# Later places for each stage's first instructions in the merged order of a hybrid decoder layer

### What is the reference?

```python
xn = rmsnorm(x, norm_mix)
z = xn @ w_in                                    # one projection for both mixers and the gates
o_a = gated linear attention(z);  o_b = window attention with sinks(z)
merged = sigmoid(gate_a) * (o_a @ w_branch_a) + sigmoid(gate_b) * (o_b @ w_branch_b)
h = x + merged @ w_out
# experts, on rmsnorm(h, norm_ffn)
q = (xt @ w_q).reshape(n, PEER_HEADS, 2, PEER_HALF)
s1, s2 = q[:, :, 0] @ keys1, q[:, :, 1] @ keys2  # 128 scores each; top 16 of each, then of the pairs
idx, g = top 16 experts of each head, their softmax
ub = jnp.take(u, ib, axis=0)
act = jax.nn.gelu(jnp.einsum('pd,ped->pe', xb, ub), approximate=False)
vb = jnp.take(v, ib, axis=0)
out = jnp.einsum('pe,ped->pd', gb * act, vb)
y = rmsnorm(h + out, norm_final)
```

### What does the change do?

A constant of 12 planned us, `LANDING`, is added to the place of every stage from the first projection after feed 1 on. The shifts add up: projection 2 stands 12 us later in the plan, its mix phases 24, feed 2 36, projection 3 48, its mix phases 60, the sample mixer 72 and feed 3 84. Within a stage all places move together. Slots have places of their own, computed from the first scores of feed 1 (unchanged) and the gaps, which are worked out from the places of feeds 2 and 3.

```diff
+LANDING = 12.0
...
-        place = feed_at[1][0] + (feed_us(1) + 6.0) * feed_at[1][1]
+        place = feed_at[1][0] + (feed_us(1) + 6.0) * feed_at[1][1] + LANDING
         for g in range(2, FEEDS):
             stretch = (1.05, 1.25)[g - 2]
             spans.append(Span(GROUP_TILES * (g - 1), GROUP_TILES, spans[-1], place, stretch))
-            place = spans[-1].end() + 8.0
+            place = spans[-1].end() + 8.0 + LANDING
             for t in MIX_PHASES[g - 1]:
                 mix_at[t] = (place, stretch)
                 place += MIX_US * stretch
             if g == FEEDS - 1:
-                sample_at = (place + 16.0, stretch)
-                place += 16.0 + SAMPLE_US * stretch
-            feed_at[g] = (place + (4.0 if kept(g) else 10.0), stretch)
-            place = feed_at[g][0] + (feed_us(g) + 6.0) * stretch
+                sample_at = (place + 16.0 + LANDING, stretch)
+                place += 16.0 + LANDING + SAMPLE_US * stretch
+            feed_at[g] = (place + (4.0 if kept(g) else 10.0) + LANDING, stretch)
+            place = feed_at[g][0] + (feed_us(g) + 6.0) * stretch + LANDING
```

### What does the profiler show before the change?

How to read it: one execution, slowest core, us unless ns; L and a number is a source line. 1 busy time by engine, 2 the same in 40 slices (tenths; PEclk the granted TensorE clock), 3 DMA queues, 4 the chain that set the end, 5 groups by cost and what they waited for, 6 DMA issues and landing times.

```text
span 3998.2 us, 40003 instructions
## 1 busy us (share of the span) xinstructions
PE 3003.1 (75%) x14004; PEld 1658.6 (41%) x14004; DVE 2397.8 (60%) x6205; ACT 763.3 (19%) x1700; POOL 2357.7 (59%) x2188
## 2 busy tenths in 40 slices
PE   8998678699677798789856657688955565565667
PEld 7987567588333455467723213345400000000111
DVE  3343877666787555566668556546566666665540
ACT  5473301333233001232213101001100000000000
POOL 0000345355677655566667657566677777777775
PEclk9999789899787899899978767888978877777999
DMA  3536699899999999999999999999999999999999
GB/s 143 197 110 213 210 394 367 294 409 408 361 373 337 395 406 361 354 391 412 413 365 364 363 330 372 392 407 412 403 410 409 409 405 407 409 407 370 399 409 351
DMA packets 435040, 1433.66 MB, mean 359 GB/s; under 512 B 50712, under 2 KB 120152, under 8 KB 414472
## 3 DMA queue, kind: packets, MB, share of 16 engines
q0 software_dynamic: 313344, 1140.99, 73.5%
q1 hardware_dynamic: 121496, 290.12, 19.7%
HBM read 1375.69 MB, written 56.43 MB: 358 GB/s over the span
## 4 chain that ended last, share of the span: by engine, by line
PE 32%; DMA 24%; POOL 23%; issue 10%; DVE 7%; ACT 3%; SPq 1%; POOLq 0%; DVEq 0%; ACTq 0%; PEldq 0%
DMA e_v_rows<-in_v,e_expT 17%; POOL e_v_rows L1967 12%; POOL e_u_rows L1957 11%; PE e_o_ps L2262 7%; PE O L1866 5%; PE X L1831 4%; DVE e_u_rows L2178 2%; DMA jb_w<-in_w_big 2%; PE X L1848 2%; PE X L919 1%; PE X L921 1%; PE X L920 1%; PE e_o_ps L919 1%; DVE jb_wl L873 1%; PE e_o_ps L920 1%
## 5 line engine op out<-in xcount | busy, mean ns | idle before, releaser
L1957 POOL DMA_INDIRECT e_u_rows<-in_u,e_expert x1024 | 1128.1, 1102 | 1030.2 <-DVE e_expert L2107 404.8
L2262 PE MATMUL e_o_ps<-e_v_rows,e_zw 128*32 128x512 f32 x4352 | 1215.5, 747 | 593.2 <-DMA e_v_rows<-in_v,e_expT 580.8
L2178 DVE CUSTOM_DVE_ANT_0 e_u_rows<-e_u_rows,e_xn 128x1024 f32<-128x1024 f32 x1088 | 1326.4, 1220 | 544.6 <-DMA e_u_rows<-in_u,e_expert 419.1
L1967 POOL DMA_INDIRECT e_v_rows<-in_v,e_expT x1088 | 1165.2, 1071 | 573.4 <-PE e_o_ps L2262 288.5
L2262 PEld LDWEIGHTS e_o_ps<-e_v_rows,e_zw 128*32 128x32 f32 x4352 | 204.3, 123 | 1478.2 <-DMA e_v_rows<-in_v,e_expT 1145.5
L1831 PE MATMUL X<-m_hold,f_ring 128*128 128x384 f32 (+1 forms) x768 | 236.2, 466 | 35.7 <-DMA f_ring<-in_w_feed 30.1
L873 DVE TENSOR_TENSOR jb_wl<-jb_w,jb_wh 128x512 fp32r<-128x512 f32 (+1 forms) x200 | 132.0, 689 | 173.6 <-ACT jb_wh L789 173.3
L1866 PE MATMUL O<-m_hold,f_ring 128*128 128x384 f32 (+1 forms) x768 | 231.3, 456 | 0.7 <-issue 0.7
L1831 PEld LDWEIGHTS X<-m_hold,f_ring 128*128 128x128 f32 x768 | 147.8, 196 | 129.0 <-issue 31.3
L1866 PEld LDWEIGHTS O<-m_hold,f_ring 128*128 128x128 f32 x768 | 144.4, 193 | 76.9 <-issue 10.8
L789 ACT ACTIVATE jb_wh<-jb_w 128x512 fp32r<-128x512 f32 (+1 forms) x200 | 120.5, 628 | 154.5 <-DMA jb_w<-in_w_big 56.2
(11 more groups left out here) (341 smaller groups left out, 4514.1 us busy)
## 6 DMA issues: line engine op xcount, KB each, us to landing
f_ring<-in_w_feed SPq DMA_DIRECT2D x60, 1024.0 KB
jb_w<-in_w_big SPq DMA_DIRECT2D x48, 1024.0 KB, 8.4
ja_w<-in_w_big SPq DMA_DIRECT2D x24, 1024.0 KB, 5.0
a_ring<-in_w_feed SPq DMA_DIRECT2D x20, 1024.0 KB
e_v_rows<-in_v,e_expT POOLq DMA_INDIRECT x1088, 9.2
e_u_rows<-in_u,e_expert POOLq DMA_INDIRECT x1024, 9.9
z_feat<-jb_stage SPq DMA_DIRECT2D x64, 192.0 KB
e_sc<-scores SPq DMA_DIRECT2D x36, 256.0 KB, 6.7
```

The source lines that it names most:

```text
L1957: pool.indirect_dma_start(u_ring[:, count % U_RING, :], None, u_dram, bass.IndirectOffsetOnAxis(ap=index, axis=0)).then_inc(u_got[count % ...
L1967: pool.indirect_dma_start(v_ring[:, count % V_RING, :], None, v_dram, bass.IndirectOffsetOnAxis(ap=expT[:, t % 2, n:n + 1], axis=0)).then_ ...
L2178: dve.tensor_tensor_reduce(u_ring[:, count % U_RING, :], u_ring[:, count % U_RING, :], xn[t % 2][:, :], 1.0, 0.0, ALU.mult, ALU.add, dots[ ...
L2262: last = pe.matmul(o_ps[32 * j:32 * (j + 1), cols], zw[:, part % 2, j, hot_col:hot_col + 32], v_ring[:, (first + j) % V_RING, cols], start ...
```

### How long did it take before?

| | |
|---|---|
| time of 3 runs | median 3999.02 us (3984.54 to 4001.76) |
| span of the profiled execution | 3998.2 us |
| its instructions | 40003 |
| TensorE (PE) busy | 3003.1 us, 75% |
| VectorE (DVE) busy | 2397.8 us, 60% |
| GpSimd (POOL) busy | 2357.7 us, 59% |
| ScalarE (ACT) busy | 763.3 us, 19% |
| moved by DMA | 1433.66 MB, mean 359 GB/s |
| of which row gathers (software queue) | 1140.99 MB |

### Faster or slower?

Run time went up by 0.62%.

The changed kernel takes 4020.06 us (median of 12 runs, 4011.94 to 4034.14), the kernel before 4001.48 us beside it. The ratio is 1.0062, with a 95% interval from 1.0046 to 1.0079: slower by some 25 us, 18 to 32 by the interval. It is not the ratio of the two medians, which lie 18.6 us apart, near the interval's lower end. The profiled execution has a span of 4020.7 us against 3998.2, the same 1433.66 MB and 40001 instructions against 40003.

A forecast was written before the change was run, and what follows sets the result against it. The prediction took the DMA engines to bound the kernel over nearly all of the time that the change touches. It summed 3999 + 18 (gap) - 7 (boundaries) = 4010 us, between 3978 and 4036 us.

The forecast's parts named there:

- Only time in which the queues run empty can be won or lost: From 500 us on, DMA share stays near 1.0 and the same bytes move, so only empty-queue time counts.
- The gap costs about 18 us net: Feed 2's queries, before slot 352: gap grows from 14 to about 50 us; 32 us of transfers minus 14 us lost.
- The boundaries give 7 us: All stage boundaries: expert stream no longer stands behind a stage's first, still waiting instruction; 7 us won in all.
- The dip near 2375 us: Stretch before feed 3, share 0.86 and 309 GB/s, some 8 us short of full, counted among the boundaries.
- Feed 3 has some 90 us of slack and keeps about half: Ahead of feed 3: no gap there; the plan's some 90 us of slack is about half kept.
- its likeliest class, within 0.5%: Whole kernel: time within 0.5% of before, chance 0.46, against 0.34 for slower and 0.2 for faster by over 0.5%.
- The case for the other side: Boundary waits of projection, mixers, sample and feed 3 give 30 us, wider gap costs only 10 us: 3979 us.

The follow-up runs named there:

- all shifts and both losses taken out: Changed kernel with slots 96 to 352 planned 3.04 us apart (gap 14 us) and the sample mixer's heads 2 and 3 behind their state load: 3985.72 us, ratio 0.9969.
- the late shifts: Kernel before with shifts only from projection 3 on (projection 3, mix phases 6 and 7, sample mixer, feed 3), gap left at 14 us: 4006.22 us, ratio 1.0025.

### Why was the prediction right, and where its terms were off?

The main cause of the slowdown is the wider gap in the plan of the expert stream. The slots of feed 2's first tile must stand behind that feed's first scores; every shift ahead of feed 2 pushes the scores and not the 352 slots before them, so the plan's gap grew from 14 to 50 us. With that gap alone and no stage shifted the kernel took 4023.8 us, ratio 1.0079 [1.0050, 1.0107]; with all shifts and the slots spaced wider, so that the gap stayed at 14 us, it took 3997.7 us, ratio 1.0006 [0.9989, 1.0023]. In the gap GpSimd can't issue a gather until one of its eight `v` buffers is free, and waits up to 46 us for the sums that free them; DMA falls to 107 GB/s from 410.

**"Only time in which the queues run empty can be won or lost": right.** The bytes are the same, and after 2500 us the windows are as full as before. The shortfall of the DMA share, summed over the kernel, grew by 30 us and the span by 22.5. It is a guide and no exact account: the traces with one boundary shifted alone (gap of 26 us) and with all shifts and both losses taken out end 18 and 19 us before that of the kernel before, with shortfalls only 1 and 3 us smaller, and what made up the rest is open.

**"The gap costs about 18 us net": right, mechanism and size.** The sum took 32 us of transfers moved to full stretches and subtracted 14 us, because TensorE does fewer sums in the stretch. With all shifts in place, the kernels with a gap of 50 and of 14 us differ by 0.56%, some 22 us give or take 10, and 18 lies within that. The gap alone took more, 0.50% to 1.07% or 20 to 43 us, and the windows from 1500 to 1700 us lost 24 us of full queue, so if anything the term was low. Nor is the cost the same for each planned microsecond: before the change 14 us of gap cost nothing measurable (closing it gave a ratio of 1.0011 [0.9993, 1.0030]). With every shift doubled and a gap of 86 us the kernel took 4029.7 us, ratio 1.0092 [1.0065, 1.0119].

**"The boundaries give 7 us": this is the step that failed, and most of the distance from the forecast is its own.** With the gap held at 14 us all seven shifts together gave 1.0006 [0.9989, 1.0023], which leaves out a gain of 7 us. By the middle values this term missed by 9 us and the gap's by 4, of the 14 us between the forecast rise of 11 and the measured one of 25. The boundaries are not alike. Ahead of projection 2 the shift does win, and in the way that was forecast, as gathers no longer stand still there: with that boundary shifted alone and no gap left, the kernel took 3983.4 us, ratio 0.9973 [0.9955, 0.9991], and moved 341 GB/s instead of 295 from 700 to 800 us. With the gap left to grow by its 12 us the same shift gave 0.9997 [0.9981, 1.0014], so nothing was left of the gain. The later shifts do not win but cost 10 us, ratio 1.0025 [1.0009, 1.0042]. The dip near 2375 us that the prediction took for a boundary is a wait inside the sample mixer, for a state load that must follow a 30 us store. A shift of a whole stage moves the load with its user and fills nothing; here the wait even grew, from 22 us to 31 or more in the four traces with the late shifts, as SyncE issued the mixer's other loads first and the store went out 31 to 34 us after its data were ready, instead of 22 in the kernel before. With the users alone moved behind the load, the kernel before took a ratio of 0.9982 [0.9966, 0.9997], and with the late shifts added 0.9983 [0.9967, 1.0000]: no cost of theirs is left that can be measured, within some 9 us.

**"Feed 3 has some 90 us of slack and keeps about half": near enough.** The plan's slack was 82 us and 34 are left; no gap opened before feed 3, and from 2500 us on the shortfall is 10.0 us against 11.0.

The pieces are about 0.8% for the gap, 0.3% back at the one boundary and 0.25% for the later shifts with their longer wait, 0.75% in all, against 0.62% measured [0.46%, 0.79%]. The prediction had 4010 us and the median is 4020, in the range, on the side that was forecast; its likeliest class, within 0.5%, was missed by a little, above all because the boundary term stood where nothing net was won. The main term was near its size, so the hit is no mere luck. But that the boundaries came to nothing net is a gain and a loss of about 10 us each that cancel, which the prediction did not have. The case for the other side, 30 us from boundary waits, did not come: with the gap cured, all seven shifts together gave nothing, and only after the mixer's wait for its state was taken out too was the kernel 12 us faster than before, ratio 0.9969 [0.9954, 0.9984].

What stays open: why the mix phases' windows from 1100 to 1300 us lose 5 us of share under the shifts ahead of feed 2, how the cost of a gap grows between 50 and 86 us, and why SyncE takes 16 us in one trace and 34 in another to issue the same loads ahead of the store. The dip at 2100 us under the shifts from projection 3 on is measured and costs no time that shows, but its cause was not tried.

### What carries over to other kernels?

When several programs are merged by planned places, moving one stream moves the other's gaps: look for the places that are computed from the moved ones before counting what the move brings. Put work off behind the wait itself, between a load and its user; a shift of load and user together changes only their neighbours. On a kernel that is bound by its DMA queues, look for windows where the queue is not full, and test each such window alone, since one trace's dip of some microseconds may cost nothing. Where a store or load on the critical chain waits for its issuing engine, look at what that engine issues before it: the chain may name another.

### What did the runs show of the hardware?

The first store of a state (1 MB, 128 x 8 rows of 1 KB) took 28 to 32 us from issue to landing in all fourteen traces. That is no price of the direction: the three stores after it took 8 to 28 us, and loads of the same size 5 to 31 us, the first load of a trace 18 to 31. A row gather of 512 KB landed 9 to 10 us after its issue by the median. What a 1 MB transfer takes beside saturating gathers thus depended on when it was issued more than on what it was.

The time that SyncE needs to issue a load is not fixed either. The two loads of `n_kk<-z_kT` took 5.8 and 6.1 us of SyncE in the kernel before and 0.8 and 0.7 us in the kernel with one boundary shifted and its gap left to grow. The cause was not tried.
